# Diff-attention with the PV product transposed and a column-wise epilogue, in a hybrid decoder layer on 8 cores

### Which function is being tuned?

```python
# SEQ 16384, D_MODEL 1024, 4 diff-attention heads (2 x 64 for q and k, 128 for v), 8 stick-breaking heads of 64
def diff_attention(q, k, v, lam, g_subln, lam_init):
    def block(args):
        s = jnp.einsum('bhcqd,bhckd->bhcqk', qblk, kh).astype(jnp.float32) * scale
        mask = kidx[None, :] <= qi[:, None]
        p = jax.nn.softmax(jnp.where(mask, s, -jnp.inf), axis=-1)
        w = p[:, :, 0] - lam * p[:, :, 1]
        return jnp.einsum('bhqk,bhkv->bhqv', w, vh)
    ...
    o = rms_norm(o, g_subln) * (1.0 - lam_init)
    return o.reshape(B, S, H * DA_V)

def reference(x, mem, positions, ...):
    u = rms_norm(h, g_mix[l]) @ w_in[l]
    ...
    ya = diff_attention(qa, ka, va, lam, g_subln[l], lam_init)
    yb = stick_breaking_attention(qs, ksb, vs)
    y = jnp.concatenate([ya.astype(h.dtype), yb.astype(h.dtype)], axis=-1)
    h = h + y @ w_out[l]
    h = h + cross_attention(rms_norm(h, g_cross[l]), rms_norm(mem, g_mem[l]), w_xq[l], w_xkv[l], w_xo[l])
    a = jnp.square(jax.nn.relu(rms_norm(h, g_mlp[l]) @ w_up[l]))
    h = h + a @ w_down[l]
    return rms_norm(h, g_final)
```

### What was edited?

The accumulators of PV change their layout from [queries × v] to [v × queries]. Before, each key tile had eight matmuls (four blocks of 128 queries, two components) with the probabilities as the stationary operand and V with an extra column of ones as the 129 moving columns. Now V is stationary and the probabilities move, 512 columns for each component, and the softmax denominators come from two more matmuls with one column of ones as stationary operand and the same 512 moving columns. On diagonal tiles all of them start at column 16·d, and GpSimd no longer clears the columns in front of it. The epilogue works on all 512 queries at once: two reciprocals over one partition, spread over 128 partitions by float32 matmuls with ones, the sum of squares over partitions by a third one, no transposes. The background weight pieces are halved to 512 columns and come every 10 tiles instead of 20, in both kinds of unit.

```diff
         def da_unit(u, slot):
-            tl = tile_list("fwd")
+            tl = tile_list("fwd", fine=True)
...
-                c0, kt = ti["c0"], ti["kt"]
+                c0, kt = ti["cf"], ti["kt"]
+                st = ti["first"]
...
-                    for r in range(c0 // 128, 4):
-                        for comp in range(2):
-                            j = r * 2 + comp
-                            st = ti["first"] and (j % 3 == 0)
-                            ins = e.matmul(acc_ap(j), lhsT=a_t[pi][:, comp, r * 128:(r + 1) * 128],
-                                           rhs=VV[slot][:, kt, 0:129], start=st, stop=False,
-                                           skip_group_check=True)
-                    return ins
-                P.op("pe", f, reads=[pb, B_VV[slot]], writes=BACC)
+                    e.matmul(psum[0][:, c0:512], lhsT=VV[slot][:, kt, 0:128], rhs=a_t[pi][:, 0, c0:512],
+                             start=st, stop=False, skip_group_check=True)
+                    e.matmul(psum[1][:, c0:512], lhsT=VV[slot][:, kt, 0:128], rhs=a_t[pi][:, 1, c0:512],
+                             start=st, stop=False, skip_group_check=True)
+                    e.matmul(psum[2][0:1, c0:512], lhsT=ones_bf[:, 0:1], rhs=a_t[pi][:, 0, c0:512],
+                             start=st, stop=False, skip_group_check=True)
+                    return e.matmul(psum[3][0:1, c0:512], lhsT=ones_bf[:, 0:1], rhs=a_t[pi][:, 1, c0:512],
+                                    start=st, stop=False, skip_group_check=True)
+                P.op("pe", f, reads=[pb, B_VV[slot], B_const], writes=[B_ps[0], B_ps[1], B_ps[2], B_ps[3]])
...
-                if i % 20 == 10:
+                if i % 10 == 5:
                     bg_step()
...
         def da_epilogue(u, mc):
-            (copy of the 8 accumulators; then for each r in range(4): 6 DVE, 3 ACT, 1 DVE, 1 PE transpose, 1 ACT)
+            chain(P, "dve", [
+                lambda e: e.reciprocal(out=rlv[0:1, 0:512], in_=psum[2][0:1, :]),
+                lambda e: e.reciprocal(out=rlv[0:1, 512:1024], in_=psum[3][0:1, :]),
+                lambda e: e.tensor_scalar(out=rlv[0:1, 512:1024], in0=rlv[0:1, 512:1024], scalar1=nlam[0:1, 0:1],
+                                          scalar2=None, op0=ALU.mult),
+            ], [B_ps[2], B_ps[3], B_small], [], B_rl)
+            P.op("act", lambda e: e.activation(out=o0s, in_=psum[0], func=AF.Copy), reads=[B_ps[0]], writes=[B_o0])
+            P.op("dve", lambda e: e.tensor_copy(out=o1s, in_=psum[1]), reads=[B_ps[1]], writes=[B_o1])
+            P.op("pe", lambda e: e.matmul(psum[2], lhsT=ones_f[0:1, 0:128], rhs=rlv[0:1, 0:512], start=True, stop=True,
+                                          skip_group_check=True), reads=[B_rl, B_small], writes=[B_ps[2]])
+            P.op("pe", lambda e: e.matmul(psum[3], lhsT=ones_f[0:1, 0:128], rhs=rlv[0:1, 512:1024], start=True,
+                                          stop=True, skip_group_check=True), reads=[B_rl, B_small], writes=[B_ps[3]])
+            chain(P, "dve", [
+                lambda e: e.tensor_tensor(out=o0s, in0=o0s, in1=psum[2], op=ALU.mult),
+                lambda e: e.tensor_tensor(out=o1s, in0=o1s, in1=psum[3], op=ALU.mult),
+                lambda e: e.tensor_tensor(out=o0s, in0=o0s, in1=o1s, op=ALU.add),
+                lambda e: e.tensor_tensor(out=o1s, in0=o0s, in1=o0s, op=ALU.mult),
+            ], [B_ps[2], B_ps[3], B_o0], [], B_o1)
+            P.op("pe", lambda e: e.matmul(psum[2], lhsT=ones_f, rhs=o1s, start=True, stop=True, skip_group_check=True),
+                 reads=[B_o1, B_small], writes=[B_ps[2]])
+            chain(P, "act", [
+                lambda e: e.activation(out=o1s, in_=psum[2], func=AF.Ln, bias=epsc, scale=1.0 / 128.0),
+                lambda e: e.activation(out=o1s, in_=o1s, func=AF.Exp, scale=-0.5),
+            ], [B_ps[2], B_small], [], B_o1)
             yi, yb = yst_ring.next()
+            P.op("dve", lambda e: e.scalar_tensor_tensor(out=yst[yi], in0=o0s, scalar=gsubc, in1=o1s,
+                                                         op0=ALU.mult, op1=ALU.mult),
+                 reads=[B_o0, B_o1, B_const], writes=[yb])
```

More of the change, by code:

```diff
@@ L217, in build_program @@
     gsub_d = din("gsub", [128, 128])
+    gsubc_d = din("gsubc", [128, 1])
     lam_d = din("lam", [128, 256])
@@ L309, in build_program @@
         gsub = af.get(128)
+        gsubc = af.get(2)[:, 0:1]
+        ones_f = af.get(128)
         lamt = af.get(256)
@@ L325, in build_program @@
         ld_const(gsub, gsub_d[:, :])
+        ld_const(gsubc, gsubc_d[:, :])
+        P.op("pool", lambda e: e.memset(ones_f, 1.0), writes=[B_small])
         ld_const(lamt, lam_d[:, :])
@@ L346, in build_program @@
             lambda e: e.tensor_scalar(out=gsub, in0=gsub, scalar1=(1.0 - lam_init), scalar2=None, op0=ALU.mult),
+            lambda e: e.tensor_scalar(out=gsubc, in0=gsubc, scalar1=(1.0 - lam_init), scalar2=None, op0=ALU.mult),
         ], [], [B_const], B_small)
@@ L658, in build_program @@
         yst_ring = Ring(P, "yst", 2)
[L659 to L665, removed]
+        o0s = af.get(512)
+        o1s = af.get(512)
+        rlv = af.get(1024)
+        B_o0 = P.buf("o0s")
+        B_o1 = P.buf("o1s")
+        B_rl = P.buf("rlv")
         onec = small[:, 16:17]
         P.op("pool", lambda e: e.memset(onec, 1.0), writes=[B_small])
-        bg_sf = [af.get(1024), af.get(1024)]
-        bg_sb = [abf.get(1024), abf.get(1024)]
+        bg_sf = [af.get(512), af.get(512)]
+        bg_sb = [abf.get(512), abf.get(512)]
         B_bgf = [P.buf("bgf0"), P.buf("bgf1")]
@@ L677, in build_program @@
             for k in range(K // 128):
-                for n0 in range(0, N, 1024):
+                for n0 in range(0, N, 512):
                     bg_pieces.append((name, src, k, n0, gc))
@@ L683, in bg_load @@
             name, src, k, n0, gc = bg_pieces[i]
-            P.dma("sp", lambda e: e.dma_start(out=bg_sf[i % 2], in_=src[k * 128:(k + 1) * 128, n0:n0 + 1024]),
+            P.dma("sp", lambda e: e.dma_start(out=bg_sf[i % 2], in_=src[k * 128:(k + 1) * 128, n0:n0 + 512]),
                   B_bgf[i % 2], writes=[B_bgf[i % 2]])
@@ L696, in bg_conv @@
                      reads=[B_bgf[j % 2], B_const], writes=[B_bgb[j % 2]])
-            P.dma("pool", lambda e: e.dma_start(out=wbf[name][:, k, n0:n0 + 1024], in_=bg_sb[j % 2]),
+            P.dma("pool", lambda e: e.dma_start(out=wbf[name][:, k, n0:n0 + 512], in_=bg_sb[j % 2]),
                   B_bgb[j % 2], reads=[B_bgb[j % 2]], writes=[B_wbf])
@@ L792, in PV_ @@
                 pi, pb = pslots[i]
-                c0, kt = ti["c0"], ti["kt"]
+                c0, kt = ti["cf"], ti["kt"]
+                st = ti["first"]
                 def f(e):
-                    ins = None
-                    for r in range(c0 // 128, 4):
-                        for comp in range(2):
-                            j = r * 2 + comp
-                            st = ti["first"] and (j % 3 == 0)
-                            ins = e.matmul(acc_ap(j), lhsT=a_t[pi][:, comp, r * 128:(r + 1) * 128],
-                                           rhs=VV[slot][:, kt, 0:129], start=st, stop=False,
-                                           skip_group_check=True)
-                    return ins
-                P.op("pe", f, reads=[pb, B_VV[slot]], writes=BACC)
+                    e.matmul(psum[0][:, c0:512], lhsT=VV[slot][:, kt, 0:128], rhs=a_t[pi][:, 0, c0:512],
[7 more added lines that the diff above has]
+                P.op("pe", f, reads=[pb, B_VV[slot], B_const], writes=[B_ps[0], B_ps[1], B_ps[2], B_ps[3]])
                 if ti["last"]:
@@ L826, in da_epilogue @@
-            P.op("dve", fc, reads=BACC, writes=[B_accs])
-            yi, yb = yst_ring.next()
[L828 to L853, removed]
@@ L1297, in make_in_maps @@
         gcols=gcols, gfin=gfin, gsub=gsub, lam=lam, ropec=ropec, cbf=cbf,
+        gsubc=np.ascontiguousarray(np.asarray(inputs["g_subln"], dtype=f32)[0][:, None]),
     )
```

### What did one profiled run look like?

One profiled execution on the slowest core, in us unless ns is written; L12 is line 12 of the kernel. 1 busy time (PEld: TensorE's weight loads), 2 busy tenths in 40 slices (PEclk: granted clock), 3 DMA queues, 4 the chain that ended last, 5 costly groups with the idle time before them and its releaser, 6 DMA issues.

```text
span 8029.7 us, 107496 instructions; the slowest of 8 cores (7890.9 to 8029.7 us)
## 1 busy us (share of the span) xinstructions
PE 5812.3 (72%) x32592; PEld 2385.7 (30%) x32592; DVE 2411.7 (30%) x3209; ACT 5217.1 (65%) x7144; POOL 1063.9 (13%) x3334
## 2 busy tenths in 40 slices
PE   3999999957776677777676777666777767454877
PEld 1444444311112331111342111233111134221554
DVE  3554444424442113444103444211343300231000
ACT  2454444469997678999577999767899966211222
POOL 2121111210001111000112000111100011000222
PEclk9998888769998778989787989878899978776988
DMA  4333333230002110001202000211000000213000
GB/s 145 115 117 105 101 102 102 82 103 17 17 12 71 41 57 18 16 17 33 63 24 62 17 17 14 71 42 55 18 11 2 1 2 2 82 50 128 22 32 22
DMA packets 105503, 404.17 MB, mean 50 GB/s; under 512 B 10736, under 2 KB 15216, under 8 KB 96496
## 3 DMA queue, kind: packets, MB, share of 16 engines
q1 hardware_dynamic: 69856, 259.91, 10.9%
q0 software_dynamic: 33792, 127.94, 4.4%
q10 hardware_dynamic: 1296, 9.44, 0.3%
HBM read 277.71 MB, written 119.54 MB: 49 GB/s over the span
## 4 chain that ended last, share of the span: by engine, by line
PE 47%; ACT 26%; issue 14%; DMA 5%; DVE 4%; POOL 3%; ACTq 1%; SPq 0%; DVEq 0%; POOLq 0%
ACT big L886 13%; ACT big L785 7%; PE pq L576 6%; PE pq L745 6%; PE pA L897 6%; PE pA L801 3%; PE pA L899 3%; PE pA L1190 3%; PE pB L1207 3%; PE pA L533 2%; PE pq L560 2%; PE pA L536 2%; PE pA L560 2%; PE pq L536 2%; PE pq L533 2%
## 5 line engine op out<-in xcount | busy, mean ns | idle before, releaser
L917 DVE TENSOR_TENSOR big<-big 128x1024 bf16<-128x1024 f32 (+21 forms) x1280 | 1304.1, 1019 | 2050.5 <-ACT big L908 1646.0
L897 PE MATMUL pA<-big 128*128 128x512 bf16 (+22 forms) x2560 | 899.7, 351 | 942.2 <-ACT big L886 461.6
L785 ACT ACTIVATE big<-pq 128x1024 bf16<-128x1024 f32 (+21 forms) x1280 | 1074.8, 858 | 450.4 <-PE pq L748 394.1
L886 ACT ACTIVATE big<-big 128x1024 bf16<-128x1024 f32 (+21 forms) x1280 | 1248.6, 975 | 59.0 <-POOL big L763 55.0
L908 ACT ACTIVATE big<-pA 128x1024 bf16<-128x1024 f32 (+21 forms) x1280 | 1099.1, 859 | 136.7 <-PE pA L899 121.2
L876 ACT ACTIVATE big<-pq 128x1024 f32<-128x1024 f32 (+21 forms) x1280 | 1086.4, 849 | 0.0
L745 PE MATMUL pq<-big 64*128 64x512 bf16 (+23 forms) x2560 | 958.6, 375 | 59.1 <-DMA big<-q_scr 59.1
L748 PE MATMUL pq<-big 64*128 64x512 bf16 (+23 forms) x2560 | 959.2, 375 | 0.0
L899 PE MATMUL pA<-big 128*128 128x512 bf16 (+22 forms) x2560 | 927.9, 363 | 0.0
L897 PEld LDWEIGHTS pA<-big 128*128 128x128 bf16 x2560 | 250.2, 98 | 1992.9 <-issue 1991.1
L801 PE MATMUL pA<-big 128*128 128x129 bf16 x6144 | 598.7, 236 | 299.5 <-ACT big L785 141.6
(11 more groups left out here) (161 smaller groups left out, 6402.3 us busy)
## 6 DMA issues: line engine op xcount, KB each, us to landing
big<-x_all SPq DMA_DIRECT2D x128, 512.0 KB, 4.0
kT_scr<-big POOLq DMA_DIRECT2D x32, 1024.0 KB, 5.2
v_scr<-big POOLq DMA_DIRECT2D x32, 1024.0 KB, 5.1
big<-kT_scr SPq DMA_DIRECT2D x32, 1024.0 KB, 5.1
big<-v_scr SPq DMA_DIRECT2D x32, 1024.0 KB, 7.9
big<-w_up SPq DMA_DIRECT2D x32, 512.0 KB, 4.3
big<-w_down SPq DMA_DIRECT2D x32, 512.0 KB, 4.2
big<-wk SPq DMA_DIRECT2D x8, 1024.0 KB, 5.5
```

The lines of the kernel that those rows point to most:

```text
L785: P.op("act", lambda e: e.activation(out=a_t[pi][:, :, c0:512], in_=Zs[i % 2][:, :, c0:512], func=AF.Exp, scale=0.125), reads=[B_Z[i % 2]] ...
L886: P.op("act", lambda e: e.activation(out=L_t[lk][:, :, c0:512], in_=e_t[k][:, :, c0:512], func=AF.Ln, bias=onec, scale=1.0), reads=[b, B_s ...
L897: e.matmul(Xb[0][:, c0:512], lhsT=mat, rhs=L_t[lk][:, 0, c0:512], start=st, stop=False, skip_group_check=True)
L917: P.op("dve", lambda e: e.tensor_tensor(out=a_t[ak][:, :, c0:512], in0=e_t[k][:, :, c0:512], in1=g_t[gk][:, :, c0:512], op=ALU.mult), read ...
```

### How fast was the old version?

| what | value |
|---|---|
| time, median of 2 runs | 8075.44 us (7945.85 to 8205.03) |
| the profiled execution | 8031.27 us, span of its slowest core 8029.7 us |
| spans of the 8 cores | 7890.9 to 8029.7 us |
| mean granted TensorE clock, dies 0 and 1 | 0.871, 0.862 |
| PE busy | 5812.3 us (72%) |
| ACT busy | 5217.1 us (65%) |
| DVE busy | 2411.7 us (30%) |
| POOL busy | 1063.9 us (13%) |

### What did the forecast say?

ScalarE and the loop scores, exponential, PV were taken to bound full tiles together, GpSimd's masks the diagonal. Full tiles +75, half clock +20, diagonal 0 to +40, epilogue none, background +15: about +130 over 7946 to 8031, 8120 us, range 7980 to 8270.

### What happened to the run time?

Change in run time: +4.2%.

| what | before | after |
|---|---|---|
| median of all runs | 8009.83 us (10 runs) | 8324.93 us (13 runs) |
| ratio after to before, 95% interval | | 1.0417 (1.0342 to 1.0492) |
| profiled execution, slowest core (7) | 8029.7 us | 8300.1 us |
| PE busy | 5812.3 us | 6243.6 us |
| ACT busy | 5217.1 us | 5195.1 us |

The change made the kernel 4.2% slower. The medians mix executions in which one die was granted a lower clock with others; the ratio is taken from the others alone. TensorE got 430 us more work and a higher mean clock; ScalarE's work stayed.

What follows compares the result with a forecast made beforehand.

Steps and rivals of the forecast that it cites:

- 1.2 to 1.25 us for a full tile: Full tiles of the diff units: expected time per tile after the change, up 0.1 us from 1.12 us.
- +75 us: Full tiles of the diff units: 0.1 us more on each of 768 tiles.
- PV before: Eight 129-column matmuls a tile, about 0.1 us busy each: PV about 0.78 us, growing to 0.86 us at full clock.
- The reason given for 1.2 to 1.25 us: Full tiles: dense matmul stretches of this kernel are granted less than full clock.
- 5 x 0.21 = 1.07 us: TensorE's need per full tile with the paired scores, so it joins or passes ScalarE as the limit.
- +15 us forecast: Twice as many background pieces put about a hundred more DMA issues in front of GpSimd's masks: perhaps +15 us.
- a way to 7850 us: Strongest other side: full clock kept on diagonal tiles and after epilogues, and mask loop 0.3 us a tile shorter without memset.
- The first half: Of the way to 7850 us: busier TensorE keeps the full clock on diagonal tiles and after epilogues.
- 0 to +40 us: 512 diagonal tiles: memset goes, about -0.15 us a tile, but four wide matmuls replace two to eight narrow ones.
- 2.1 and 1.5 us forecast: Tiles at half clock after each epilogue: 2.1 us after the change instead of 1.5, about +20 us in all.
- about 18 us and no gain: Epilogue, 16 times: two reciprocals of 3.4 us, three float32 matmuls of 1.7 us, some 6 us elementwise; 17.2 us before.

### Why was the prediction wrong?

The forecast was 8120 us, 1.5% slower at the most likely, with 1.2 to 1.25 us for a full tile, 0.1 us more than before. The direction was right and the size was not: the measured ratio is 1.0417 (1.0342 to 1.0492), the median 8324.93 us, and a full tile went from 1.133 to 1.388 us.

**Main cause, shown: the softmax denominators on TensorE.** They used to ride as a 129th moving column of V; after the change they are two more matmuls of 512 columns per key tile. With the denominators done for one tile per block only, a full tile fell from 1.388 back to 1.123 us (1.133 before the change), and the ratio to 1.0104. The full tiles are about 202 us of the 314 us that the attention phase of core 0 grew by, where +75 us had been forecast; on core 7 they are 215 of 322 us, 12 of them from a stretch at a granted clock of 0.81.

**The term that was mis-sized: PV before.** The prediction took 0.1 us for a 129-column matmul, a busy time averaged over stretches at both clock levels (598.7 us over 6144), and put PV at 0.78 us, so that 0.86 us after looked like little. At full clock the timeline has 0.54 us for the eight, seven steps of 0.056 us and 0.15 us to the scores, against 1.05 us for PV and denominators after: PV grew by half a microsecond a tile and not by 0.08. The rows of one tile at clock 1.00 were there to be read; a mean over both levels was used beside a full-clock figure for the other side. The reason given for 1.2 to 1.25 us, that dense stretches get less than full clock, did not hold either: on cores 0 to 3 every full tile behind the twelfth of a block ran at 1.00 after the change.

**A term that was missing: changes of shape.** The prediction took 5 x 0.21 = 1.07 us for TensorE's work in a tile. The steps in the trace are 0.21 us between matmuls of one stationary shape and 0.31 to 0.33 us where it changes (128x128 to 128x1, to 64-row scores, and back), three times a tile, which gives 1.38 us. Two of the three were there before and had not been counted; the third is new. With 128 columns of ones instead of one, the step between the second PV matmul and the first denominator fell from 0.31 to 0.21 us, for the same number of moving columns. The Trainium skill states the kind of thing in "TensorEngine Tiling (Array Packing)", Key Properties: changing the tiling mode, not just the tile, drains the engine. It gives no price; 0.1 us a change is what these traces show. That a single stationary column is such a change of mode, and that the 0.1 us is a drain, no run here shows.

**What bounds a full tile.** Before, by the sum of the rows, it was the loop through the two score buffers (not tested on the kernel before itself, where TensorE and ScalarE were busy 65.88 and 71.11 of 80 us): 0.54 us from the start of the scores to the exponential, 1.02 us for it, 0.15 us to PV, 0.54 us from there to the scores of the tile after next, 2.25 us for two tiles, 1.13 us each, as measured. After, it is TensorE's own work: moving the scores of tile i+2 ahead of PV left the tile at 1.383 us. The same loop, now 0.54 + 1.02 + 0.15 + 1.05 us for two tiles, gives 1.38 us too, so both limits coincide. That is why widening the column of ones to 128, which takes 0.1 us off TensorE's work, gave 0.05 us alone, and 0.1 us (1.388 to 1.292) together with the new order of scores.

**The background pieces: +15 us forecast, about 100 to 115 us measured.** Putting them back took 115 us off the attention phase of core 7 (the stretch at clock 0.81 left out), and 98 us where the denominators were left out in both kernels. The prediction counted a hundred more DMA issues in front of the masks, 0.15 us each. A cost of that kind is there, and larger: on the diagonal of the stick-breaking units the step behind a piece is about 1.4 us longer than its neighbours, while on full tiles, which have no mask, it is not. The larger part was a wait across queues that the prediction had not seen. With a step every 10 tiles the second step of a unit needs a weight piece whose load stands behind the next unit's K, V and Q loads; GpSimd's store waits for it in order, and the masks wait behind the store, 18 to 20 us on core 7 in three of four diff units, and 23.7 us for one step in the first stick-breaking unit. With pieces of 1024 columns every 20 tiles, as before, the stalls were gone, the stick-breaking units fell from 3397.2 to 3332.6 us, and the ratio was 1.0249 (1.0109 to 1.0390). With both causes taken away the kernel was where it had been, 0.9979 (0.9929 to 1.0030).

**The diagonal and the clock.** The prediction named a way to 7850 us: a busier TensorE keeps the full clock on diagonal tiles and behind epilogues. The first half came true. The granted clock on the second eight diagonal tiles of a block rose from 0.63 to 0.99, and for the third eight from 0.50 to 0.90; of the first twelve tiles of the blocks, 28 lay wholly at half clock in place of 45. But that was worth little: 1.38 to 1.32 us a tile for the second eight, and 13 us in all on the diagonal once the stall is taken out, where 0 to +40 us had been forecast. Each full tile that still ran at half clock cost 1.98 us instead of 1.48, near the 2.1 and 1.5 us forecast.

**The epilogue: forecast about 18 us and no gain; measured 17.1 us, 17.2 before.** The two reciprocals over one partition take 3.35 us each, as long as one over 128 partitions (3.36 us in the cross-attention), and two float32 matmuls of about 1.9 us and a third of 2 us are on the path. The twelve epilogues that lie inside units took 242.0 us before and 238.6 us after on core 7, and 233.8 and 238.5 us on core 0. So what the change was named for, dropping the transposes, gave nothing that stands out from the differences between cores.

### What carries over to other kernels?

Count TensorE's moving columns per tile before changing which operand is stationary: a column of ones that rides on V costs one column in 129, as a matmul of its own it costs a whole stream, and a narrower stationary operand does not make the stream cheaper but adds a change of shape (0.31 against 0.21 us here). Read both sides of such a sum from one stretch at one clock. When a background transfer is made finer, look at which in-order queues its steps share with large loads and with work on the path: a piece needed earlier can stall behind loads that were harmless at the old distance.

### What was not expected of the hardware?

A matmul with one stationary column behind one with 128 starts 0.31 us after it, against 0.21 us for equal shapes, and its weight load of 0.08 us is not overlapped; widening it to 128 columns (0.10 us) overlaps it again. A reciprocal over 1x512 takes 3.35 us, one over 128x512 takes 3.36 us. And a busier TensorE was granted more clock in the kernel that is slower: 0.893 on the mean of die 0 in the profiled execution, where the fastest executions of the kernel before have 0.875 to 0.881 on all cores.
